# Two attentions: probabilities turned by TensorE transposes, the softmax reciprocal applied to the output

**Profile.** How to read it: one execution, slowest core, us unless ns; L and a number is a source line. 1 busy time by engine, 2 the same in 40 slices (tenths; PEclk the granted TensorE clock), 3 DMA queues, 4 the chain that set the end, 5 groups by cost and what they waited for, 6 DMA issues and landing times.

```text
span 3005.9 us, 58771 instructions
## 1 busy us (share of the span) xinstructions
PE 2822.4 (94%) x24329; PEld 2686.7 (89%) x24329; DVE 1212.1 (40%) x2396; ACT 762.1 (25%) x1396; POOL 797.3 (27%) x556
## 2 busy tenths in 40 slices
PE   7997887779999999999999999898999999999996
PEld 6996765567899999999999999677999999999996
DVE  5137676657342212121114699875142121221223
ACT  4003434426232121121122210345041121211211
POOL 2221000000453232232237322010632332332344
PEclk9998999999999999999999999899999999999998
DMA  6594000000211111111111211202111111111112
GB/s 152 59 62 43 4 3 2 3 7 17 96 41 35 56 42 42 49 40 44 50 38 46 106 46 51 81 1 75 42 43 42 50 37 48 49 35 49 49 35 74
DMA packets 54003, 138.68 MB, mean 46 GB/s; under 512 B 7248, under 2 KB 23248, under 8 KB 53584
## 3 DMA queue, kind: packets, MB, share of 16 engines
q1 hardware_dynamic: 53840, 136.31, 18.0%
HBM read 119.71 MB, written 16.59 MB: 45 GB/s over the span
## 4 chain that ended last, share of the span: by engine, by line
PE 80%; issue 7%; DVE 6%; ACT 3%; POOL 1%; SPq 1%; DMA 1%; POOLq 0%; ACTq 0%; DVEq 0%
PE PS L331 22%; PE PS L333 22%; PE PS L332 22%; PE PS L1540 3%; PE PS L1491 2%; PE PS L1566 2%; PE PS L1089 1%; PE PS L982 1%; DVE h_lo L503 1%; POOL w_lo L459 1%; SPq L1813 1%; PE PS L1101 1%; DVE xx L1420 1%; PE PS L1039 1%; PE PS L1104 1%
## 5 line engine op out<-in xcount | busy, mean ns | idle before, releaser
L331 PE MATMUL PS<-h_hi,w_hi 128*128 128x384 f32 (+1 forms) x3456 | 1133.8, 328 | 38.7 <-DVE h_lo L503 26.0
L332 PE MATMUL PS<-h_lo,w_hi 128*128 128x384 f32 (+1 forms) x3456 | 1131.3, 327 | 0.0
L333 PE MATMUL PS<-h_hi,w_lo 128*128 128x384 f32 (+1 forms) x3456 | 1131.2, 327 | 0.0
L459 POOL TENSOR_TENSOR w_lo<-w_raw,w_hi 128x1024 fp32r<-128x1024 f32 (+2 forms) x208 | 474.2, 2280 | 1084.2 <-ACT w_hi L425 1084.2
L331 PEld LDWEIGHTS PS<-h_hi,w_hi 128*128 128x128 f32 x3456 | 651.4, 188 | 41.0 <-issue 39.2
L332 PEld LDWEIGHTS PS<-h_lo,w_hi 128*128 128x128 f32 x3456 | 651.6, 189 | 0.3
L333 PEld LDWEIGHTS PS<-h_hi,w_lo 128*128 128x128 f32 x3456 | 651.3, 188 | 0.0
L425 ACT ACTIVATE w_hi<-w_raw 128x1024 fp32r<-128x1024 f32 (+2 forms) x208 | 201.9, 970 | 890.2 <-PE PS L333 853.9
L750 DVE TENSOR_TENSOR x<-PS,x 128x384 f32 (+2 forms) x240 | 128.4, 536 | 544.4 <-PE PS L333 535.0
L333 PE MATMUL PS<-hid_hi,w_lo 128*128 128x384 f32 (+1 forms) x1056 | 347.0, 329 | 0.0
L331 PE MATMUL PS<-hid_hi,w_hi 128*128 128x384 f32 (+1 forms) x1056 | 346.8, 328 | 0.0
(11 more groups left out here) (255 smaller groups left out, 2696.7 us busy)
## 6 DMA issues: line engine op xcount, KB each, us to landing
w_raw<-in_w_gu SPq DMA_DIRECT2D x88, 512.0 KB, 3.5
w_raw<-in_w_d SPq DMA_DIRECT2D x48, 384.0 KB, 3.1
w_raw<-in_w_e SPq DMA_DIRECT2D x20, 512.0 KB, 5.9
w_raw<-in_w_o SPq DMA_DIRECT2D x20, 512.0 KB, 3.5
x<-in_x SPq DMA_DIRECT2D x4, 1536.0 KB, 9.0
x_home<-x SPq DMA_DIRECT2D x1, 4352.0 KB, 13.9
w_raw<-in_w_oe SPq DMA_DIRECT2D x8, 512.0 KB, 6.3
w_raw<-in_w_d SPq DMA_DIRECT2D x16, 256.0 KB, 2.6
```

The lines of the kernel that those rows point to most:

```text
L331: pe.matmul(out, w_h, a_h, start=k == 0, stop=False)
L332: pe.matmul(out, w_h, a_l, start=False, stop=False)
L333: last = pe.matmul(out, w_l, a_h, start=False, stop=k == kn - 1)
L459: pool.tensor_tensor(w_lo[slot][:, 0:kn, :], w_raw[slot][:, 0:kn, :], w_hi[slot][:, 0:kn, :].bitcast(F32), ALU.subtract).then_inc(sm["w_lo ...
```

**Timings so far.**

| | us |
|---|---|
| time, median of 3 runs | 3011.86 (3007.72 to 3012.05) |
| span of the profiled execution | 3005.9 |
| first attention, about | 681 to 767 |
| second attention, about | 1902 to 2085 |
| PE, DVE, ACT, POOL busy, whole span | 2822.4, 1212.1, 762.1, 797.3 |
| PE, DVE, ACT busy, 680 to 768 | 84.11, 62.03, 57.42 |
| PE, DVE, ACT busy, 1900 to 2087 | 164.78, 129.58, 96.58 |

**Task.**

```python
def attend(q, k, v, bias, mask, sink):
    s = jnp.einsum('...qhgd,...khd->...hgqk', q, k).astype(jnp.float32) * (HEAD_DIM ** -0.5) + bias
    if mask is not None:
        s = jnp.where(mask, s, NEG_INF)
    if sink is None:
        p = jax.nn.softmax(s, axis=-1)
    else:
        sk = sink.astype(jnp.float32)[..., None, None]
        m = jnp.maximum(jnp.max(s, axis=-1, keepdims=True), sk)
        e = jnp.exp(s - m)
        p = e / (jnp.sum(e, axis=-1, keepdims=True) + jnp.exp(sk - m))
    return jnp.einsum('...hgqk,...khd->...qhgd', p.astype(v.dtype), v)
```

**Modification.**

- The turning matmul against the diagonal becomes a transpose against the identity, and waits for the exponential instead of the diagonal; the diagonals are gone.
- VectorE still makes the reciprocals. GpSimd spreads them into a tile `share` (rows x 128), TensorE transposes it behind the value products into bank 7, ScalarE copies the result to SBUF (`scale`), and VectorE multiplies the output by it where it only copied it.
- A value block is turned directly behind the scores of its step, into a free part of the score banks, and is copied by VectorE behind the softmax scores; the next scores in that bank wait for the copy.
- The layer norm's sums all use bank 1 (two banks before), and its squares on GpSimd are interleaved with the new copies. Two tiles of the layer norm move in memory.

```diff
@@ TensorE, scores
                 if n >= cfg["score_sets"]:
                     pe.wait_ge(se["max_ready"], 2 * (n - cfg["score_sets"]) + 2)
+                    pe.wait_ge(se["vt_ready"], min(n - cfg["score_sets"] + 1, cfg["v_turns"]))
...
+                if n < cfg["v_turns"]:
+                    bank, c0 = cfg["v_turn"](n)
+                    last = pe.transpose(PS[0:rows, bank, c0:c0 + P], cfg["v"](m)[:, b * P:b * P + rows], ident[:, :])
                 last.then_inc(se["sc_done"], 1)
@@ TensorE, norm_sums
-                    if g > 1:
-                        pe.wait_ge(sm["lnc_ready"] if ready is None else sm["lnr_ready"], g if g == 4 else g - 1)
+                    if g:
+                        pe.wait_ge(sm["lnc_ready"] if ready is None else sm["lnr_ready"], g)
...
                     pe.wait_ge(se["max_ready"], 2 * n)
+                    pe.wait_ge(se["vt_ready"], n)
...
-                        last = pe.matmul(PS[:, 1 + 2 * (g % 2), P:P + QN], ones[:, :], src[:, i, g * QN:(g + 1) * QN],
+                        last = pe.matmul(PS[:, 1, P:P + QN], ones[:, :], src[:, i, g * QN:(g + 1) * QN],
@@ TensorE, turn
-                        pe.wait_ge(se["diag_ready"], 2 * n + h + 1)
+                        pe.wait_ge(se["exp_done"], 2 * n + h + 1)
...
-                    last = pe.matmul(PS[0:keys, 4 + (k + i // 4) % 3, (i % 4) * P:(i % 4) * P + rows],
-                                     mem["s"][0:rows, n % SLOTS, h, first + kb * P:first + kb * P + keys],
-                                     mem["diag"][0:rows, n % SLOTS, h, 0:rows], start=True, stop=True)
+                    last = pe.transpose(PS[0:keys, 4 + (k + i // 4) % 3, (i % 4) * P:(i % 4) * P + rows],
+                                        mem["s"][0:rows, n % SLOTS, h, first + kb * P:first + kb * P + keys],
+                                        ident[0:rows, 0:rows])
@@ TensorE, values
-                last.then_inc(se["pv_done"], 1)
-
-            each_step((scores, 0), (turn_v, 0), (turn, TURN_LAG), (values, VALUE_LAG))
+                pe.wait_ge(se["share_ready"], n + 1)
+                pe.transpose(PS[:, 7, P:P + rows], mem["share"][0:rows, n % 2, :, :].rearrange("p h d -> p (h d)"),
+                             ident[0:rows, 0:rows]).then_inc(se["pv_done"], 1)
+
+            each_step((scores, 0), (turn, TURN_LAG), (values, VALUE_LAG))
@@ ScalarE
+            def scale(n):
+                rows = shape_of(cfg, n % BLOCKS)[0]
+                act.wait_ge(se["pv_done"], n + 1)
+                act.activation(mem["scale"][:, 0:rows], PS[:, 7, P:P + rows], ACT.Copy).then_inc(se["scale_ready"], 1)
...
-                each_step((exps, 0), (evac, TURN_LAG), (lambda n: norm(n) if n == ROOT_STEP else None, 0),
+                each_step((exps, 0), (evac, TURN_LAG), (scale, VALUE_LAG), (lambda n: norm(n) if n == ROOT_STEP else None, 0),
                           (lambda n: norm(n) if n != ROOT_STEP else None, TURN_LAG))
             else:
-                each_step((exps, 0), (evac, TURN_LAG))
+                each_step((exps, 0), (evac, TURN_LAG), (scale, VALUE_LAG))
@@ VectorE
-            def diagonal(n):
+            def shares(n):
...
                 dve.reciprocal(st[0:rows, i, 2, :], st[0:rows, i, 1, :]).then_inc(se["inv_ready"], 1)
-                dve.wait_ge(se["inv_ready"], n + 1)
-                for h in range(2):
-                    dve.tensor_scalar(mem["diag"][0:rows, i, h, 0:rows], ident[0:rows, 0:rows],
-                                      st[0:rows, i, 2, h:h + 1], None, ALU.mult).then_inc(se["diag_ready"], 1)
...
             def out(n):
...
-                dve.wait_ge(se["pv_done"], n + 1)
-                dve.tensor_copy(cfg["q"](m)[:, b * P:b * P + rows], PS[:, 7, 0:rows]).then_inc(se["o_ev"], 1)
-
-            each_step((stage_v, 0), (soft_scores, 0), (diagonal, 1), (out, VALUE_LAG), (more_taps, 0))
+                dve.wait_ge(se["scale_ready"], n + 1)
+                dve.tensor_tensor(cfg["q"](m)[:, b * P:b * P + rows], PS[:, 7, 0:rows], mem["scale"][:, 0:rows],
+                                  ALU.mult).then_inc(se["o_ev"], 1)
+
+            each_step((soft_scores, 0), (stage_v, 0), (shares, 1), (more_taps, 0), (out, VALUE_LAG))
@@ GpSimd
+        def att_pool(pool, cfg):
+            mem, se = cfg["mem"], cfg["sems"]
+
+            def share(n):
+                rows = shape_of(cfg, n % BLOCKS)[0]
+                pool.wait_ge(se["inv_ready"], n + 1)
+                if n >= 2:
+                    pool.wait_ge(se["pv_done"], n - 1)
+                pool.tensor_copy(mem["share"][0:rows, n % 2, :, :],
+                                 mem["stat"][0:rows, n % SLOTS, 2, :].unsqueeze(2).broadcast_to([rows, 2, HD]))\
+                    .then_inc(se["share_ready"], 1)
...
+            each_step((share, 0), (norm_squares, 0))
```

More of the change, by code:

```diff
@@ L246, in attention_memory @@
                                 ("k_cache", [P, heads_k, cache_blocks * P]), ("v_cache", [P, cache_blocks, v_width]),
-                                ("pt", [P, 2, pt_blocks, P]), ("diag", [P, SLOTS, 2, P]),
+                                ("pt", [P, 2, pt_blocks, P]), ("share", [P, 2, 2, HD]), ("scale", [P, P]),
                                 ("stat", [P, SLOTS, 3, 2])]:
@@ L256, in trunk @@
         bias_first_a = at("a_bias_first", [P, 2, 2 * P + 1], m_diag0)
-        ln_t = const("ln_t", [P, 4, NT])
-        ln_r = const("ln_r", [P, NT])
-        assert cursor[0] <= BIG0, (cursor[0], BIG0)
+        ln_r = at("ln_r", [P, NT], BIG0 - tok)
+        ln_t = at("ln_t", [P, 4, NT], BIG0 - 5 * tok)
+        assert cursor[0] <= BIG0 - 5 * tok and o + 4 * 2 * 5 * P <= BIG0 - tok
         cursor[0] = hid0
@@ L284, in trunk @@
         sm = {n: sem(n) for n in names}
-        at_names = "zero_col vtr_done vt_ready sc_done max_ready exp_done inv_ready diag_ready pt_done pt_ev pv_done o_ev"
+        at_names = "vt_ready sc_done max_ready exp_done inv_ready share_ready pt_done pt_ev pv_done scale_ready o_ev"
         at_sems = [{n: sem(f"{tag}_{n}") for n in at_names.split()} for tag in "ac"]
@@ L1550, in values @@
                 pe.wait_ge(se["pt_ev"], turns_through(cfg, n + 1))
-                pe.wait_ge(se["vt_ready"], min(n + VALUE_LAG + 1, cfg["v_turns"]))
+                pe.wait_ge(se["vt_ready"], min(n + 1, cfg["v_turns"]))
                 if n:
@@ L1668, in norm_read @@
                     z = z_buf[:, :, g * QN:(g + 1) * QN]
-                    bank = 1 + 2 * (g % 2)
-                    dve.scalar_tensor_tensor(z, PS[:, bank:bank + 1, P:P + QN].broadcast_to([P, 4, QN]), -1.0 / 512, z,
+                    dve.scalar_tensor_tensor(z, PS[:, 1:2, P:P + QN].broadcast_to([P, 4, QN]), -1.0 / 512, z,
                                              ALU.mult, ALU.add).then_inc(sm["lnc_ready"], 1)
@@ L1674, in norm_read @@
                     dve.wait_ge(sm["lnv_done"], g + 1)
-                    dve.tensor_scalar(ln_r[:, g * QN:(g + 1) * QN], PS[:, 1 + 2 * (g % 2), P:P + QN], 1.0 / 512, LN_EPS,
+                    dve.tensor_scalar(ln_r[:, g * QN:(g + 1) * QN], PS[:, 1, P:P + QN], 1.0 / 512, LN_EPS,
                                       ALU.mult, ALU.add).then_inc(sm["lnr_ready"], 1)
@@ L1691, in diagonal @@
                 dve.wait_ge(se["exp_done"], 2 * n + 2)
+                if n >= SLOTS:
+                    dve.wait_ge(se["share_ready"], n - SLOTS + 1)
                 dve.reciprocal(st[0:rows, i, 2, :], st[0:rows, i, 1, :]).then_inc(se["inv_ready"], 1)
-                dve.wait_ge(se["inv_ready"], n + 1)
-                for h in range(2):
-                    dve.tensor_scalar(mem["diag"][0:rows, i, h, 0:rows], ident[0:rows, 0:rows],
-                                      st[0:rows, i, 2, h:h + 1], None, ALU.mult).then_inc(se["diag_ready"], 1)
             def stage_v(n):
                 m, b = divmod(n, BLOCKS)
-                if cfg["shared_v"] and m:
+                if n >= cfg["v_turns"]:
                     return
                 rows = P if b < BLOCKS - 1 else DEC
-                dve.wait_ge(se["vtr_done"], n + 1)
-                dve.tensor_copy(mem["vt"][0:rows, m % cfg["vt_slots"], b, :], PS[0:rows, 7, 0:P])\
+                bank, c0 = cfg["v_turn"](n)
+                dve.wait_ge(se["sc_done"], n + 1)
+                dve.tensor_copy(mem["vt"][0:rows, m % cfg["vt_slots"], b, :], PS[0:rows, bank, c0:c0 + P])\
                    .then_inc(se["vt_ready"], 1)
@@ L1748, in conv_taps, with norm_squares @@
             return run
[L1751 to L1755, removed]
+        def att_pool(pool, cfg):
[8 more added lines that the diff above has]
+                    .then_inc(se["share_ready"], 1)
+            def norm_squares(n):
+                g = n - MEAN_STEP
+                if cfg["norm"] and 0 <= g < 4:
+                    pool.wait_ge(sm["lnc_ready"], g + 1)
+                    z = z_buf[:, :, g * QN:(g + 1) * QN]
```

(13 more changed lines are left out.)

**Effect.** The edit hardly moved the run time (-0.24%).

| | before | after |
|---|---|---|
| time, median of 13 runs | 3012.15 us (3007.72 to 3020.2) | 3005.47 us (2999.36 to 3008.79) |
| ratio to before | | 0.9976 (95% interval 0.9969 to 0.9983) |
| span of the profiled execution | 3005.9 | 3003.6 |
| first attention | 85.8 | 94.4 |
| between the two | 1136.7 | 1137.5 |

What follows compares the result with a forecast made beforehand. The prediction took TensorE to bound both attentions before, with a new ring pacing the first after the change. It summed 14 + 2 - 3 = 13 us and predicted 3024 us, between 3010 and 3034 us.

Steps and rivals of the forecast that it cites:

- a ring in the first attention: First attention: exponentials, evacuation, factor copy, output multiply and next scores in a loop, 2.63 us a step against 2.09; 14 us added.
- factor transposes and the last factor copy: Second attention: factor transposes net of value turns, and the last factor copy behind the SiLU, add 2 us.
- VectorE's relief: First steps of the second attention, where VectorE is full of convolution taps: removing the diagonals takes 3 us off.
- I expect no gain from that on TensorE: Turning matmuls made transposes: no gain on TensorE, from 0.128 us per transpose against 0.136 or 0.112 us per diagonal matmul.
- strongest way to the other side: Transposes in long rows at half the cost of matmuls: about 1.1 us off each five-block second-attention step, 3003 us in all.
- faster: The outcome that the changed kernel takes less time than before: chance 0.10, against 0.16 within 0.2% and 0.74 slower.
- the ring is shorter than TensorE's own step of about 5 us, so it adds little: Second attention: the loop through the factor copy takes less than TensorE's step of about 5 us, so adds little.
- The factor transpose: TensorE, both attentions: one added transpose of the factor tile per step, about 0.15 us.
- The value turn: TensorE: turning a value block behind the scores gives back about the factor transpose's 0.15 us where one is made.

**Why the prediction was wrong, and where it was right.**

The prediction was 3024 us from +14 us for a ring in the first attention (scores, exponentials, evacuation, the new factor copy and the output multiply, each waiting for the last), +2 us for factor transposes and the last factor copy, and -3 us for VectorE's relief; on 3011.86 us that sum gives 3024.9. The time was 3005.5 us. The main cause is that turning the probabilities by transposes halved TensorE's turning time, which the prediction put at no gain.

**The step that failed: "I expect no gain from that on TensorE".** The prediction compared eight transposes in 1.02 us with "eight diagonal matmuls" in 1.09 us, as if the counts were of blocks. They are of instructions. A step of the first attention has four blocks to turn (two heads, two key blocks), and the page wrote x8; a full step of the second has ten, and it wrote x20. In these traces a float32 matmul is two instructions (20 in 2.23 us for ten blocks) and a float32 transpose is one (10 in 1.09 us). The change took the turning instructions of the second attention from 528 to 264 and a ten-block turn from 2.23 us to 1.09 us. This is the main cause of the measured outcome: with the turns put back to matmuls, all else as in the changed kernel, the time is 3016.97 us instead of 3005.47 us; the second attention is 13.3 us longer, the first 1.5 us shorter. In the kernel before, the transposes alone, with the result left unnormalized, made 2985.41 us of 3011.05 us. The Trainium skill, "TensorE: Matmul & The Clock Gate", section "Terms", calls the transpose mode four times faster for float32; by that the ten-block turn would be about 0.56 us, an estimate from that page, and the measured 1.09 us is a factor of 2.05, so here the measurement decides.

The prediction named half-cost transposes as its strongest way to the other side, with the right price for the turn (1.1 us off each five-block step), and gave "faster" a chance of 0.10 on the miscounted row. Counting the blocks in the code would have settled it. That its time for this case, 3003 us, lies near the measured one is in part luck: it took 22 us off the second attention, where transposes alone gave 13.7 us, and put 14 us on the first, where 8.6 us were measured.

**The ring: right in kind, too large.** ScalarE's factor copy behind the evacuation closed a ring through VectorE, as said. It was put at 2.63 us a step and measured 2.44 us. The evacuation held the factor copy back 0.48 us, not 0.57, and the output multiply held the next softmax scores back 0.20 us, not 0.29: each started before the one ahead of it on its engine had ended (the evacuation ran from 741.57 to 742.15, the factor copy began at 742.05). The first attention rose from 85.8 to 94.4 us, 8.6 us and not 14. Moving the factor copy ahead of the evacuation alone brought it to 79.2 us and the whole to 2990.77 us. So that place in the order cost about 15 us as it stood. It ate all that the transposes would have given in the first attention (85.8 to 72.9 us by themselves), and more. Under the prediction's own premise the ring would hardly have shown: with matmul turns TensorE's own step, with the factor transpose in it, is 2.6 us and paces the first attention, not the ring. All that the change adds cost 9.6 us in kernels that keep the matmul turns and build no diagonals (3007.39 to 3016.97 us), where the prediction had 14 + 2 us.

**The second attention: "the ring is shorter than TensorE's own step of about 5 us, so it adds little".** The ring is 4.23 us and the old step was 5.01 us, so the comparison was right. But with the turn halved TensorE's step fell to 1.35 + 0.26 + 1.09 + 1.24 + 0.26 = 4.2 us (scores, value turn, turn, values, factor transpose), about equal to the ring. Opening the ring gave 3.5 us there. A bound that is harmless beside one cost has to be looked at again when that cost is the one in doubt.

**The small terms.** The factor transpose costs 0.26 us on the chain, not 0.15. The value turn, which was to give about that much back behind the scores, cost 0.26 us in its old place and 0.26 us in the new one. The relief of VectorE, put at 3 us, measured 3.7 us alone (3007.39 us with the diagonals left out and the turns still matmuls), with an interval of 0.6 to 6.3 us. The 2 us for factor transposes and the last copy were not measured by themselves.

What stays open: the two single edits to the kernel before (transposes, 13.7 us; no diagonals, 4.6 us) would add up to 18.3 us in the second attention, if they add, and the change gained 15.0 us. Among the waits of the changed kernel's second attention are 10.5 us in which scores waited for the value copy that now lies in their bank:

```profile
PE PS L1492 <- DVE c_vt L1704: 10.5, 13, 2.0
```

The page gives the sum in us, the count and the longest. How much of that would have been another wait anyway was not tried, nor was the move of the layer norm's sums into one bank, or of the taps ahead of the output multiply. Nor is it known why the first attention is 1.5 us shorter with the turns put back to matmuls.

**What to carry to other kernels.**

Before two rows are compared by time per instruction, count in the code how many operations the instructions stand for: x20 for ten float32 matmuls beside x1 for one transpose is a factor of two that the mean duration doesn't show. When a small operation is added to an engine that sits between two others, ask where in that engine's order it lands: a copy of 0.26 us behind an evacuation cost 15 us more over 72 steps than the same copy in front of it. And when a change moves little, look at its stages apart, since +8.6 and -15.0 us call for different work.

**What the runs showed of the hardware.**

A GpSimd copy took longer beside long work on VectorE. Timeline of the changed kernel, second attention: the same copy of 128x128, once beside convolution taps and once with short work on VectorE:

```profile
1975.23 1.49 DVE L1743 SCALAR_TENSOR_TENSOR z_buf<-u_buf,conv_par,zc 128x1024 f32<-128x1024 f32 x2
...
1975.55 1.11 POOL L1760 COPY c_share<-c_stat 128x128 f32<-128x128 f32 x1 [2.75 <-PE PS L1562]
...
1979.73 0.30 POOL L1760 COPY c_share<-c_stat 128x128 f32<-128x128 f32 x1 [3.08 <-PE PS L1562]
```

It took 1.11 us and 0.30 us. All such copies before the last tap (1919 to 1976) took 0.54 to 1.38 us, and those from 1979 to 2055 took 0.29 or 0.30 us (three from 2063 on, beside layer norm multiplies of 1.27 us on VectorE, took 0.51 to 0.78 us); over the stage they averaged 708 ns, and 296 ns in the first attention, where there are no taps. No run isolates the cause. The copy stands nowhere on the chain of waits of these two stages.

A wait of 1.67 us for the value copy was followed by slow matmuls. After the gap the eight norm matmuls took 3.68 us, where other groups of eight took 2.00 to 2.07 us:

```profile
1999.98 3.68 PE L1518 MATMUL PS<-z_buf,ones 128*128 128x272 f32 x8 [1.67 <-DVE c_vt L1704]
```

By stretch (us, then busy time and count of PE, its weight loads, DVE, ACT and POOL, the granted clock, DMA share and GB/s):

```profile
1996.00:2000.00 4.00, 2.33 (x22) 1.31 (x21) 2.64 (x8) 1.69 (x6) 0.34 (x2) 0.98 0.00 0
2000.00:2004.00 4.00, 4.00 (x10) 2.77 (x12) 0.00 (x0) 0.00 (x0) 2.11 (x2) 0.60 0.01 2
2004.00:2008.00 4.00, 2.17 (x16) 1.02 (x14) 2.84 (x8) 2.17 (x6) 0.14 (x1) 1.00 0.00 0
```

The granted clock was 0.98, then 0.60, then 1.00 of full speed: for most of the middle stretch it stood at its lower level, 1.2 GHz, behind a stretch in which TensorE was busy 2.33 of 4 us. Here a short wait on TensorE was followed by about as much lost time again, 3.68 - 2.07 = 1.61 us. Transposes in the mix did not bring the clock down: in the kernel with the factor copy ahead of the evacuation, the granted clock was 1.00 from 705 to 760, with 53.69 us of 55 busy.
